# A two-layer diffusion backbone on eight cores: order of the work ahead of attention, place of one norm, engine of the norm shifts, issue place of one weight load

### What does this kernel compute?

```python
def modulate(x, norm_w, shift, scale):
    return rms_norm(x, norm_w) * (1 + scale) + shift

def channel_mixer(h, w1, w2):
    return jnp.square(jax.nn.relu(h @ w1)) @ w2

for i in range(DEPTH):                      # DEPTH = 2, D_MODEL = 1024, D_FF = 4096
    hp = modulate(xp, norm_mix[i], sh1_p, sc1_p)
    hs = modulate(xs, norm_mix[i], sh1_s, sc1_s)
    if i % 2 == 0:                          # pooling mixer + multi-head latent attention, 8 heads
        mp, ckv_new, krope_new = pool_mla_context(hp, *p0)
        ms = pool_mla_latent(hs, cache_l0_mla_ckv, cache_l0_mla_krope, *p0)
    else:                                   # neighbourhood attention, 16 heads
        mp, k_new, v_new = na_context(hp, w_in_l1, na_q_norm_l1, na_k_norm_l1, w_out_l1)
        ms = na_latent(hs, cache_l1_na_k, cache_l1_na_v, w_in_l1, ..., rel_bias_l1, w_out_l1)
    xp = xp + g1_p * mp
    xs = xs + g1_s * ms
    xp = xp + g2_p * channel_mixer(modulate(xp, norm_mlp[i], sh2_p, sc2_p), mlp1[i], mlp2[i])
    xs = xs + g2_s * channel_mixer(modulate(xs, norm_mlp[i], sh2_s, sc2_s), mlp1[i], mlp2[i])
```

### Which lines change?

It has four parts. The tasks ahead of attention come in another order, with the last keys' statistics and their closing after the fourth task, not the fifth (`CUT`). In layer 1's front VectorE does the products of norm `c3` after all of the first block's tasks, not after the first one; ScalarE does the root for the first queries ahead of the shifts of `c3`; and the second block's tasks begin with a value tile. All eight shifts of every norm run on ScalarE, and GpSimd has none. In layer 1's feed-forward GpSimd issues the weights of group 1 ahead of its squares for the last norm, not after all norms.

```diff
--- before.py
+++ after.py
@@ -86,7 +86,7 @@
 
 def a_add(name):
 
-    return tuple(range(8)) if name[0] == "c" else A_ADD
+    return tuple(range(8))
 
 
 UNITS = 55
@@ -160,8 +160,9 @@
     return n // 12, n % 12
 
 
-PRO = [("Q", 0, tb) for tb in range(1, 4)] + [("K", 0, 0)] + [("V", t) for t in range(4)] + [("K", 0, 1)]
+PRO = [("Q", 0, 1), ("K", 0, 0), ("V", 0), ("V", 1), ("Q", 0, 2), ("K", 0, 1), ("V", 2), ("V", 3), ("Q", 0, 3)]
 PRO += [("V", t) for t in range(4, 8)] + [("Q", 0, 0)]
+CUT = 4
 PREP = list(PRO)
 for g_ in range(8 * UNITS):
     PREP += [t for t in tasks(g_) if t[0] != "A" or t[2] == 0]
@@ -580,7 +581,7 @@
         KQ1 = [("k", 0), ("q", 0), ("q", 1), ("k", 1), ("k", 2), ("k", 3), ("q", 2)]
         KQS = [(0,) + k for k in KQ0] + [(c,) + k for c in range(1, 8) for k in KQ1]
         KQ_AT = {k: i for i, k in enumerate(KQS)}
-        PRO1 = {0: [("v", 0, 0), ("st", 0, "k", 0), ("v", 0, 1), ("st", 0, "q", 0)], 1: [("st", 0, "k", 1), ("v", 0, 2), ("v", 0, 3)],
+        PRO1 = {0: [("v", 0, 0), ("st", 0, "k", 0), ("v", 0, 1), ("st", 0, "q", 0)], 1: [("v", 0, 2), ("st", 0, "k", 1), ("v", 0, 3)],
                 2: [("st", 0, "k", 2), ("v", 0, 4), ("st", 0, "q", 1), ("v", 0, 5)],
                 3: [("st", 0, "k", 3), ("v", 0, 6), ("st", 0, "q", 2), ("v", 0, 7)]}
 
@@ -1168,11 +1169,11 @@
 
             eng.wait_ge(mx_ev.sem, mx_ev.at(3, 3))
             eng.wait_ge(pd_ev.sem, pd_ev.at(3, 3))
-            for task in PRO[:5]:
+            for task in PRO[:CUT]:
                 prep(task)
             k_stat(9, 0, 4)
             turn(1)
-            for task in PRO[5:]:
+            for task in PRO[CUT:]:
                 prep(task)
             eng.wait_ge(c_cp.sem, c_cp.at(1))
             eng.wait_ge(st_sq.sem, st_sq.at("k", 9, 3))
@@ -1830,9 +1831,9 @@
                 t.then_inc(nr1.sem, nr1.up(c, j))
 
             for tb in range(4):
+                if tb == 1:
+                    norm("c3")
                 for task in PRO1[tb]:
-                    if tb == 0 and task == PRO1[0][1]:
-                        norm("c3")
                     if task[0] == "st":
                         kq_evac(*task[1:])
                     else:
@@ -2196,6 +2197,7 @@
             kq_sq(0, "q", 0)
             norm_rs("c3")
             kq_rs(0, "k", 0)
+            kq_rs(0, "q", 0)
             norm_add("c3")
             for tb in range(4):
                 sts = [t for t in PRO1[tb] if t[0] == "st"]
@@ -2203,7 +2205,7 @@
                     for task in sts:
                         kq_sq(*task[1:])
                 for task in sts:
-                    if task != ("st", 0, "k", 0):
+                    if tb:
                         kq_rs(*task[1:])
             table(0)
             eng.wait_ge(x_sp.sem, x_sp.at(3))
@@ -2258,14 +2260,6 @@
                 for c in G_SQ:
                     mul(sqv[:, c, :], x[:, c, :], x[:, c, :]).then_inc(n_sqg.sem, n_sqg.up(name, c))
 
-            def norm_add(name):
-                _, h, n, layer, _, sh, cd, _, tm, _, _ = NORMS[name]
-                for c in G_ADD:
-                    eng.wait_ge(n_t.sem, n_t.at(name, c))
-                    t = eng.tensor_scalar(out=h[:, c, :], in0=tm[(N_AT[name] * 8 + c) % 3][:, 0:n], scalar1=MOD(layer, sh, cd)[:, c:c + 1],
-                                          scalar2=None, op0=ALU.add)
-                    t.then_inc(n_hg.sem, n_hg.up(name, c))
-
             def ada_load(m):
                 layer, pc = m // 12, m % 12
                 s = ada_slot(m)
@@ -2422,7 +2416,7 @@
             for task in PRO:
                 prep(task)
             ada_load(4)
-            eng.wait_ge(pk_ro.sem, pk_ro.at(0, 1))
+            eng.wait_ge(pq_ro.sem, pq_ro.at(0, 3))
             eng.memset(Vh[:, 8:24, :, 64:128], 1.0).then_inc(a_set.sem, a_set.up(1))
             eng.wait_ge(a_set.sem, a_set.at(1))
             for g in range(8 * UNITS):
@@ -2438,7 +2432,6 @@
             for tb in range(4):
                 if tb < 3:
                     norm_sq("m0.%d" % (tb + 1))
-                norm_add("m0.%d" % tb)
             eng.wait_ge(out_mm.sem, out_mm.at(3, 7))
             for v in Vb:
                 t = eng.memset(v[:, :, :, 64:128], 1.0)
@@ -2498,11 +2491,10 @@
                 if c == 6:
                     mlp(1, 0, 1)
             for si in range(3):
+                if si == 2:
+                    mlp(1, 1, 2)
                 norm_sq("m1.%d" % si)
-                if si:
-                    norm_add("m1.%d" % (si - 1))
-            norm_add("m1.2")
-            mlp(1, 1, 8)
+            mlp(1, 2, 8)
 
 
         def sync(eng):
```

### What did one profiled run look like?

The page is one execution under the profiler, slowest core; times in us unless marked ns, Lnnn a source line. Parts: engine busy times, 40 slices in busy tenths (PEclk is TensorE's granted clock), DMA queues, the critical chain, the costliest instruction groups (busy, mean ns, idle before and its releaser), DMA issues.

```text
span 2148.4 us, 32099 instructions; the slowest of 8 cores (2126.0 to 2148.4 us)
## 1 busy us (share of the span) xinstructions
PE 1905.9 (89%) x9628; PEld 853.2 (40%) x9628; DVE 1276.6 (59%) x1853; ACT 1075.5 (50%) x1442; POOL 404.9 (19%) x361
## 2 busy tenths in 40 slices
PE   2898867999999999799999996898889897999998
PEld 1343412444343334344444442444444333444443
DVE  0455545655556527366666686477777646556657
ACT  3354546888888974311111125487888834121120
POOL 2312253433333116200000014000011015000000
PEclk9899969999999999999999997999999888999999
DMA  9841031758685421422222235132324422332233
GB/s 184 145 77 25 18 83 47 118 105 124 111 118 111 118 59 21 59 40 40 40 40 40 40 89 119 28 62 45 52 49 74 86 96 34 43 62 40 43 56 118
DMA packets 108322, 153.61 MB, mean 72 GB/s; under 512 B 14208, under 2 KB 70464, under 8 KB 106624
## 3 DMA queue, kind: packets, MB, share of 16 engines
q0 software_dynamic: 72224, 82.38, 27.4%
q1 hardware_dynamic: 35936, 69.19, 10.4%
HBM read 216.58 MB, written 17.33 MB: 109 GB/s over the span
## 4 chain that ended last, share of the span: by engine, by line
PE 75%; DVE 7%; issue 6%; DMA 5%; ACT 4%; POOL 2%; another core or an unknown queue 1%; DVEq 0%; ACTq 0%; SPq 0%; POOLq 0%
PE psum L689 75%; DMA x_b<-xall 2%; DVE x L1401 2%; DMA w<-w_mlp 2%; DVE tmp_m L1401 1%; ACT E L1875 1%; DVE KTL L1401 1%; DMA T<-rbt 1%; DVE PL L1404 1%; POOL h_mlp L2265 1%; POOL sq L2245 0%; ACT rden L1875 0%; ACT sstat L1875 0%; ACT rs_h L1876 0%
## 5 line engine op out<-in xcount | busy, mean ns | idle before, releaser
L689 PE MATMUL psum<-h_mlp,w 128*128 128x512 bf16 (+1 forms) x2240 | 508.0, 382 | 32.8 <-DMA w<-w_mlp 18.8
L1875 ACT ACTIVATE PT<-psum 128x1024 bf16<-128x1024 f32 (+1 forms) x440 | 422.9, 988 | 70.9 <-PE psum L689 63.7
L1875 ACT ACTIVATE relu<-psum 128x512 f32<-128x512 f32 (+1 forms) x224 | 131.5, 589 | 539.7 <-PE psum L689 526.9
L689 PE MATMUL psum<-act,w 128*128 128x512 bf16 (+1 forms) x1792 | 383.7, 376 | 8.2 <-DVE xT L1401 8.2
L689 PEld LDWEIGHTS psum<-h_mlp,w 128*128 128x128 bf16 x2240 | 219.8, 99 | 293.4 <-issue 54.2
L1404 DVE TENSOR_TENSOR act<-relu 128x512 bf16<-128x512 f32 (+1 forms) x224 | 152.8, 685 | 244.2 <-ACT relu L1875 244.2
L689 PE MATMUL psum<-QT,KT 96*128 96x512 bf16 (+2 forms) x896 | 255.2, 367 | 30.0 <-issue 16.5
L689 PEld LDWEIGHTS psum<-act,w 128*128 128x128 bf16 x1792 | 175.5, 98 | 213.5 <-issue 9.5
L689 PE MATMUL psum<-PT,Vh 128*128 128x512 bf16 (+2 forms) x896 | 255.2, 367 | 0.6 <-ACT PT L1875 0.6
L1401 DVE SCALAR_TENSOR_TENSOR xT<-psum,mods,xT 128x512 f32<-128x512 f32 (+1 forms) x288 | 207.2, 732 | 31.7 <-PE psum L689 9.0
L1401 DVE SCALAR_TENSOR_TENSOR x<-psum,mods,x 128x512 f32<-128x512 f32 x216 | 159.2, 749 | 33.7 <-PE psum L689 14.1
(11 more groups left out here) (182 smaller groups left out, 2110.6 us busy)
## 6 DMA issues: line engine op xcount, KB each, us to landing
w<-w_mlp POOLq DMA_DIRECT2D x32, 1024.0 KB, 15.0
w<-w_ada POOLq DMA_DIRECT2D x24, 1024.0 KB, 14.0
x_b<-xall POOLq DMA_DIRECT2D x9, 1024.0 KB, 17.6
T<-rbt SPq DMA_DIRECT2D x16, 512.0 KB, 3.9
RA<-scr_k SPq DMA_DIRECT2D x40, 192.0 KB, 5.0
xT<-xall SPq DMA_DIRECT2D x3, 2048.0 KB, 17.9
x<-scr_x SPq DMA_DIRECT2D x3, 2048.0 KB, 32.2
RB<-scr_k SPq DMA_DIRECT2D x40, 128.0 KB, 5.5
```

Of the source, the lines that this page charges most:

```text
L689: return eng.matmul(out, lhsT=lhsT, rhs=rhs, start=start, stop=stop)
L1875: return eng.activation(out=out, in_=in_, func=func, scale=scale)
```

### How fast was the old version?

| | |
|---|---|
| median of 3 runs | 2149.79 us (2143.51 lowest, 2394.93 highest) |
| the profiled execution | 2150.0 us, span of the slowest core 2148.4 us |
| spans of the cores | 2126.0 to 2148.4 us, mean granted TensorE clock 0.953 to 0.962 |
| busy: TensorE, VectorE, ScalarE, GpSimd | 89%, 59%, 50%, 19% |
| chain that ended last | TensorE 75%, VectorE 7%, issue 6%, DMA 5%, ScalarE 4%, GpSimd 2% |
| one norm shift (128x512), median | 0.722 us on ScalarE, 2.064 us on GpSimd |
| ahead of attention: first task of `PRO`, first scores | 264.43 us, 293.70 us |

### What happened to the run time?

The edit saved 1.1% of the run time.

In the first comparison, five executions of each kernel, the changed kernel took 0.9885 of the time before, 95% interval 0.9836 to 0.9935; two of its executions took 2119.4 and 2130.7 us, against a median of 2150.1 us before. So the change gives 25 to 31 us, 1.2 to 1.5%, which is inside the 2% band and clear of the noise.

A forecast was written before the change was run, and what follows sets the result against it. The prediction took TensorE to bound the kernel nearly everywhere and counted its waits at four places: 12, 16, 4 and 1 to 2 us, about 33 us of 2149.8. It took 31, forecasting 2119 us, range 2103 to 2136.

The forecast's parts named there:

- The stop for weights in layer 0 goes whole: Layer 0's feed-forward: without GpSimd's shifts the second group's weights land before TensorE needs them, removing its whole 9.2 us wait.
- The two waits for relu in front of it: Layer 0's feed-forward: TensorE's two waits for relu before the weight stop shrink by about 1 us.
- The whole term: Layer 0's feed-forward: weight stop, relu waits and half-clock matmuls together give 12 us.
- matmuls at half clock: Layer 0's feed-forward: eight or so matmuls behind the long stop, 0.43 us each instead of 0.22, give back 1.5 us.
- Layer 1's feed-forward gives 16 us: Layer 1's feed-forward: earlier load removes a 9.65 us stop, shift waits lose about 4, less half-clock time gives about 3.
- the gain from ScalarE's shifts: Layer 1's feed-forward: TensorE's waits of 4.91 and 2.0 us for GpSimd's shifts lose about 4 us.
- shifts that delay relu: Strongest slower case: ScalarE's added shifts delay relu and c3's later products hold bank 7 and loads; ends at 2155 us.
- The move of the load in layer 1 by hand matters: Layer 1's feed-forward: issued ahead of the last squares, the load leaves near 1784 us, not 1809.95, and lands before need.
- Ahead of attention, 4 us: Ahead of attention: TensorE waits 14.1 us for rotary products; statistics close about 7 us sooner, giving 4 us.
- Layer 1's front, 1 to 2 us: Layer 1's front: first keys leave VectorE about 3 us sooner, v_out frees sooner, the 8.5 us stop shortens; 1 to 2 us.
- Norm c3's products did cost TensorE a wait later: Layer 1's front: c3's 5 us of VectorE work now stand before the second block's values, limiting the gain.
- The scale by the slowest core: Whole kernel: terms sum to about 33 us of 2149.8, or 1.5%; 31 us taken.

### Why was the prediction right, and where its steps missed?

The main cause of the gain is where the second group's weight loads of the two feed-forwards stand in GpSimd's instruction order. Before, GpSimd issued them behind its shifts and, in layer 0, behind clearing a buffer, and TensorE stood idle for them up to 9.2 us in layer 0 and 9.65 us in layer 1. In the changed kernel layer 0's loads leave sooner only because GpSimd has no shifts ahead of them, and layer 1's for that reason and because they were also moved by hand. With the loads alone issued sooner the kernel took 0.993 of the time before (interval 0.9913 to 0.9947), about 15 us of the 25 to 31 us that the whole change gives. With the shifts alone moved to ScalarE, which frees GpSimd and so lets the same loads leave sooner, it took 0.991 (2126.9 against 2146.5 us, two executions). Neither kernel has a wait for these weights left on any core. The two overlap: both remove the same stops, and only 4 us separate them.

*The stop for weights in layer 0 goes whole (9.2 us).* Right. GpSimd issues the load 8.3 us after TensorE's first matmul on h_mlp, was 27.3 us, and TensorE passes the place without waiting. The two waits for relu in front of it shrank from 2.49 and 3.28 us to 1.53 and 2.49 us, 1.8 us where 1 was forecast. The whole term was put at 12 us and measured 10.9 us on core 3 (72.0 to 61.1 us for the stage). The 1.5 us of it that were to come from matmuls at half clock did not come there: eight matmuls ran about 0.43 us apart behind the 9.17 us stop, and seven still do behind the 2.49 us wait. On five other cores the stage took 59.4 to 59.7 us.

*Layer 1's feed-forward gives 16 us.* Nearly: 14.5 us on the core that had waited longest (355.9 to 341.4 us). The 9.65 us stop is gone. The step that missed is the gain from ScalarE's shifts, put at 4 us of waits: the waits went from 4.91 and 1.96 us to 2.99 and 1.89 us, so 2.0 us. The reason is on the rows: ScalarE now ends TensorE's wait itself, as its relu stands behind all eight shifts and, for the middle block, behind four squares too. Its 0.72 us per shift matched VectorE's pace, as argued, so what the prediction named as the danger, shifts that delay relu, came in part. For the first of the two waits the rows show one thing more. VectorE's eight products took 8.44 us, where those of the next norm took 5.39 us, because the first of them took 3.77 us while GpSimd's squares ran; ScalarE stood 1.96 us for it. With the load of layer 1 left where it was, the eight took 7.21 us. Of the remaining 2.9 us (14.5 less 11.6 us of waits) some 2.3 us are matmuls that no longer run at half clock: 17 before and 6 after, 0.21 us each. In the first 55 us of this stage the granted clock was 0.84 before and is 0.97 after. Before, nine matmuls behind the 4.91 us stop and eight behind the 9.65 us stop came 0.43 us apart, where the kernel's usual pace is 0.21 to 0.22 us, so they ran at the lower of the two levels, 1.2 and not 2.4 GHz. The Trainium skill, page TensorE: Matmul & The Clock Gate, section "What's actually happening", lists two states of the clock gate, idle at 1.2 GHz and busy at 2.4 GHz. The pace of 0.43 and 0.21 us in this stage agrees, and here a stop cost more than its own length. In the profile after, core 4 was granted 0.81 over 35 us in which its TensorE was busy 34.91 us, and that level is neither of the two.

*The move of the load in layer 1 by hand matters.* The prediction took it as the cause of that term; it isn't needed. With the shifts alone on ScalarE the load left 5.2 us after the first matmul on h_mlp, and layer 1's feed-forward was as short, 340.2 to 341.9 us. The move has a price of its own: it sets GpSimd's squares onto VectorE's first product in the way that takes 3.77 us, and TensorE's first wait there is 2.99 us with it and 1.77 us without.

*Ahead of attention, 4 us.* Too much: 2.6 us (29.3 to 26.7 us, the same with this part alone). The statistics did close 7 us sooner, the transposition 12.8 us after the first task, was 19.9 us. But the 14.1 us of waits for the rotary products, from which the term was read, are those of the whole span, and only 10.5 us of them lie in this stage; they fell to 7.6 us. Two queries now stand behind the transposition, and from there to the first scores it takes 13.9 us, was 9.4 us, so 4.6 of the 7.2 us are spent again. Putting work between waits that form a chain doesn't shorten the chain.

*Layer 1's front, 1 to 2 us.* Too little: 3.0 us on core 3, and 54.2 to 54.9 us against 57.3 to 58.5 us with this part alone (though five of 40 cores with the old front took 54.7 to 55.4 us too). The first keys' output left VectorE 9.5 us after the front's first value matmul, was 13.1 us, as argued. What was under-sized is what hangs on it: SyncE issues the store of v_out behind that of k_out, so v_out was free 13.2 us after the start, was 19.3 us, 6.1 us sooner and not 3. Of these, 3.7 us are the store's sooner issue; the other 2.4 us are a shorter time from its issue to the next write of v_out, 2.5 us and not 4.9 us, and why that is so stays open. So TensorE's wait for Vb fell from 8.46 to 2.50 us. Norm c3's products did cost TensorE a wait later, as forecast: 3.3 us, for ScalarE's squares of the second keys, which stand behind c3's shifts.

*The scale by the slowest core.* The sum was read off core 3, which had the longest stops (18.8 us for w_mlp, against 2.8 us on core 7). That is the right core for this metric, and it explains why the sum held: with all stops gone the cores differ by 10 us (2108.7 to 2118.9 us), where they differed by 22 us.

The forecast of 2119 us met the 2119.4 us of one execution and the 2119.8 us that four others have as their median. By the first ratio alone (2150.1 x 0.9885 = 2125.4 us) it is 6 us low; part of that comparison is the execution of 2130.7 us, in which one pair of cores ran layer 1's front and attention at a granted clock of 0.68 to 0.81. What sets that off stays open. It came in none of the four later executions of the changed kernel. It isn't of the change alone: in one execution of the kernel before, cores 0 and 1 had mean clocks of 0.947 and 0.942 and it took 2157.8 us.

The total was helped by luck. Two errors had opposite signs (4 us too much in three terms, 1.5 us too little in one), and the 31 us that were taken stand 2 us under the sum of the terms, about 33 us, for no stated reason; on core 3 the four stages gave 31.0 us (10.9, 14.5, 2.6 and 3.0). The parts measured alone, 19.6 us (all shifts on ScalarE) + 2.6 us (the order ahead of attention) + 3.5 us (layer 1's front), sum to 25.7 us, between what the two comparisons of the whole gave.

### What carries over to other kernels?

An engine with few instructions of its own can still set the time through what it issues: look at where in its order each transfer stands, and what it does ahead of it that isn't needed for it. Taking work off that engine and moving the transfer forward are two ways to the same gain, so measure each alone before adding them up. A transfer moved forward also shifts what stands behind it: here GpSimd's squares came to lie on a VectorE instruction that then took five times as long. And read such a stop on every core: the luckiest core here stood 2.8 us for its weights, the slowest 18.8 us.

### What did the runs show of the hardware?

A product of a norm on VectorE (128x512 or 128x448, f32) took 0.67 to 0.75 us in all eight profiles wherever no GpSimd instruction ran beside it. Beside GpSimd's shifts it took up to 1.18 us, beside GpSimd's squares 0.75 to 3.78 us, and how long hung on how the two met. Core 3 in layer 1's feed-forward, first the changed kernel (the second VectorE row is its first product alone), then the kernel with the shifts alone on ScalarE:

```profile
1768.28 4.03 POOL L2247 TENSOR_TENSOR sq_m<-x 128x512 bf16<-128x512 f32 x4
1769.09 8.44 DVE L1402 SCALAR_TENSOR_TENSOR tmp_m<-x,mods,rs_m 128x512 f32<-128x512 f32 x8 [2.60 <-ACT rs_m L1876]
1769.09 3.77 DVE L1402 SCALAR_TENSOR_TENSOR tmp_m<-x,mods,rs_m 128x512 f32<-128x512 f32 x1 [2.60 <-ACT rs_m L1876]
1782.39 5.39 DVE L1402 SCALAR_TENSOR_TENSOR tmp_m<-x,mods,rs_m 128x512 f32<-128x512 f32 x8 [0.68 <-ACT rs_m L1876]
```

```profile
1771.85 4.93 POOL L2245 TENSOR_TENSOR sq_m<-x 128x512 bf16<-128x512 f32 x4 [10.61 <-PE psum L689]
1773.43 7.21 DVE L1401 SCALAR_TENSOR_TENSOR tmp_m<-x,mods,rs_m 128x512 f32<-128x512 f32 x8 [2.60 <-ACT rs_m L1875]
```

Where the squares had begun 1.6 us before the products, two products took 1.52 us each and the four squares 4.93 us. Where they had begun 0.8 us before, the first product took 3.77 us, to the end of the last square and 0.55 us on, and the squares only 4.03 us. A product of 3.77 us stands once on each of the eight cores in the three profiles in which layer 1's load was moved by hand, and in none of the other five. No run took the squares away.

The same pair of weight loads, issued together, reached TensorE after quite different times on neighbouring cores. In the kernel before, in layer 0 (start of the issue, start of the first matmul behind it, cores 6 and 7; each core counts from its own start):

```profile
870.95 1.74 POOL L2323 DMA_DIRECT2D w<-w_mlp  x2
...
886.77 8.47 PE L689 MATMUL psum<-h_mlp,w 128*128 128x512 bf16 x29 [8.57 <-DMA w<-w_mlp]
```

```profile
867.73 1.73 POOL L2323 DMA_DIRECT2D w<-w_mlp  x2
...
876.42 18.94 PE L689 MATMUL psum<-h_mlp,w 128*128 128x512 bf16 x87 [1.45 <-DMA w<-w_mlp]
```

Core 7 issued 3.2 us sooner and had its weights after 8.7 us, core 6 after 15.8 us. In all four pairs (0 and 1, 2 and 3, 4 and 5, 6 and 7), and in both layers, the core that issued first by its own count had the shorter time, 8.7 to 14.5 us against 10.4 to 17.0 us. No row says how far the two counts of a pair lie apart, and in three of the eight cases the issues differ by only 0.15 to 0.54 us, so there the order is not certain. With the second load held back the times were 8.7 to 12.7 us, so the load's partner is one part of it. That the neighbour is the other part is read from the pattern only; no run took the neighbour's load away. The Trainium skill, page HBM Reference, section "Specifications (TRN2)", says that the two cores of a domain share its bandwidth; the pattern fits that, and no run here measures the share.
